# Projections moved between dense stretches and attention steps in a four-layer hybrid attention kernel

**Profiler page.** How to read it: one execution, slowest core, us unless ns; L and a number is a source line. 1 busy time by engine, 2 the same in 40 slices (tenths; PEclk the granted TensorE clock), 3 DMA queues, 4 the chain that set the end, 5 groups by cost and what they waited for, 6 DMA issues and landing times.

```text
span 3207.3 us, 70774 instructions; the slowest of 8 cores (3196.5 to 3207.3 us)
## 1 busy us (share of the span) xinstructions
PE 2936.0 (92%) x26768; PEld 1759.8 (55%) x26768; DVE 1617.7 (50%) x4057; ACT 2014.5 (63%) x2675; POOL 329.9 (10%) x512
## 2 busy tenths in 40 slices
PE   5989999998999999989999998999998879899896
PEld 3545666544566654456666454566655645556463
DVE  3355664534556545355564626555455443635445
ACT  3547888552788875268889435888845544546453
POOL 0122000001300000130000012100001111010100
PEclk8999999999999999999999999999999989999998
DMA  9512222325222122411223240211026847564451
GB/s 189 104 17 26 26 26 41 55 36 77 26 27 26 28 35 34 73 23 18 27 26 54 42 71 3 23 13 16 15 80 133 119 59 101 80 81 87 44 99 55
DMA packets 285354, 169.83 MB, mean 53 GB/s; under 512 B 168544, under 2 KB 276320, under 8 KB 282976
## 3 DMA queue, kind: packets, MB, share of 16 engines
q0 software_dynamic: 228544, 99.11, 26.1%
q1 hardware_dynamic: 56480, 66.20, 6.7%
HBM read 230.81 MB, written 33.55 MB: 82 GB/s over the span
## 4 chain that ended last, share of the span: by engine, by line
PE 72%; ACT 9%; DVE 8%; issue 6%; DMA 3%; POOL 1%; SPq 0%; another core or an unknown queue 0%; DVEq 0%; ACTq 0%; POOLq 0%
PE ps L641 34%; PE ps L1019 16%; PE ps L905 10%; PE ps L982 10%; ACT arena L1163 7%; DVE arena L1582 2%; DVE arena L1595 2%; DMA arena<-dfts 1%; DVE mixT L1582 1%; ACT arena L1167 1%; POOL arena L2178 1%; DVE xT L1582 1%; DMA wblk<-w_in 1%; PE ps L701 1%; PE ps L946 1%
## 5 line engine op out<-in xcount | busy, mean ns | idle before, releaser
L1163 ACT ACTIVATE arena<-ps 128x1024 bf16<-128x1024 f32 (+2 forms) x1430 | 1371.7, 1020 | 333.4 <-PE ps L982 277.3
L1019 PE MATMUL ps<-arena 128*128 128x129 bf16 (+1 forms) x11232 | 806.8, 219 | 48.5 <-ACT arena L1163 19.9
L1019 PEld LDWEIGHTS ps<-arena 128*128 128x128 bf16 x11232 | 616.9, 98 | 339.2 <-issue 336.3
L982 PE MATMUL ps<-arena 64*128 64x512 bf16 (+3 forms) x3168 | 513.1, 362 | 55.9 <-ACT arena L1163 28.2
L1582 DVE TENSOR_TENSOR arena<-arena 128x512 f32<-128x512 bf16 (+2 forms) x594 | 408.6, 691 | 108.4 <-ACT arena L1163 61.3
L905 PE MATMUL ps<-hT,wblk 128*128 128x512 bf16 x1536 | 392.6, 386 | 0.0
L1595 DVE COPY arena<-ps 128x387 f32<-128x387 f32 (+4 forms) x344 | 157.5, 500 | 362.5 <-PE ps L1019 327.7
L641 PE MATMUL ps<-hT,wblk 128*128 128x512 bf16 x1280 | 287.9, 387 | 25.2 <-DMA wblk<-w_in 14.9
L982 PEld LDWEIGHTS ps<-arena 64*128 64x128 bf16 x3168 | 144.8, 93 | 289.1 <-issue 212.7
L641 PE MATMUL ps<-wblk,hT 128*128 128x128 bf16 (+1 forms) x3584 | 281.1, 235 | 5.9 <-DVE arena L1939 3.5
L1595 DVE CAST arena<-ps 128x512 bf16<-128x512 f32 x176 | 121.4, 690 | 299.4 <-PE ps L905 179.9
(11 more groups left out here) (136 smaller groups left out, 2528.0 us busy)
## 6 DMA issues: line engine op xcount, KB each, us to landing
wblk<-w_ada POOLq DMA_DIRECT2D x20, 1024.0 KB, 9.1
wblk<-w_in POOLq DMA_DIRECT2D x76, 256.0 KB, 6.6
arena<-dfts SPq DMA_DIRECT2D x16, 1024.0 KB, 7.1
wblk<-w_in POOLq DMA_DIRECT2D x12, 1024.0 KB, 10.5
wblk<-w_out POOLq DMA_DIRECT2D x10, 1024.0 KB, 8.5
arena<-xs SPq DMA_DIRECT2D x16, 512.0 KB, 10.8
mixT<-w_in POOLq DMA_DIRECT2D x20, 256.0 KB, 6.2
ys<-arena SPq DMA_DIRECT2D x8, 512.0 KB, 8.3
```

The lines of the kernel that those rows point to most:

```text
L982: mm = pe.e.matmul(out=M.psum.ap[:, b0 + lane, col:col + n * 128], lhsT=KT[rows, j * 128:(j + 1) * 128], rhs=QT[rows, s.q0 + qt0 * 128:s.q ...
L1019: mm = pe.e.matmul(out=acc, lhsT=et[:, lane, col + t * 128:col + (t + 1) * 128], rhs=vv, start=bank not in begun, stop=s.last, skip_group_ ...
L1163: return act.e.activation(**kw).then_inc(M.act_wrote.up(name), 1)
```

**Old kernel.**

- median of 3 runs: 3212.88 us (3212.52 to 3604.65)
- the profiled execution: 3208.29 us, span 3207.3 us
- cores of the profile: 3196.5 to 3207.3 us, granted clock 0.971 to 0.974
- TensorE matmul busy: 2936.0 us (92%)
- ScalarE busy: 2014.5 us (63%)
- VectorE busy: 1617.7 us (50%)
- chain that ended last: PE 72%, ACT 9%, DVE 8%, issue 6%, DMA 3%

**Task.**

```python
def mixer_layer(x, shift, scale, gate, norm_g, w_in, lam, lam_init, diff_g, sink, w_f, w_out, ..., ctx=None):
    h = rms_norm(x, norm_g) * (1.0 + scale) + shift
    qa, ka, va, qbq, kbk, vbv, uc, z = split(h @ w_in)
    if ctx is None:
        oa = diff_attention(qa, ka, va, lam)
        ob = sink_attention(qbq, kbk, vbv, sink)
        new_ctx = (ka, va, kbk, vbv)
    else:
        k_all = concat([rope(ka), kc_a]); v_all = concat([va, vc_a])
        oa = diff_attention(rope(qa), k_all, v_all, lam)
        ob = banded_sink_attention(rope(qbq), rope(kbk), vbv, kc_b, vc_b, sink)
    oa = rms_norm(oa, diff_g) * (1.0 - lam_init)      # o = softmax(s0) v - lam * softmax(s1) v
    oc = fourier_mix(uc, w_f)
    mix = concat([oa, ob, oc]) * silu(z)
    return x + gate * (mix @ w_out), new_ctx
```

**Change tried.** In the sample path, the local attention's projections of blocks 2 and 3 (two q, one k, one v each, and their rotations) leave the dense stretch and are placed among the local steps, ahead of head 0's units; q and k of local attention are cut into three parts and its v into two. A new placement shares work by size over these steps. The waits ahead of a local job cover only the blocks that it reads. The local masks are made in two halves, with the modulation weights' load between them. A head's cached keys are turned at step 14 of its second block instead of step 10. In the prompt path, head 0's projections of block 0 go to the dense stretch (after local attention's of block 1), the others move up; output products take steps 16 to 18 as 4 + 2 + 2 instead of 3 + 2 + 3, the squares and statistics come one step earlier, and the eight norm pieces are spread over steps 20 to 23. In the prompt path VectorE scales a finished head (rstd) ahead of a step's units, no longer behind them and the sums.

```diff
--- before.py
+++ after.py
@@ -230,20 +230,26 @@
 
         u = []
         late = []
-        for b in range(self.nblk):
-            for a in (("q", 4, b), ("q", 5, b), ("k", 4, b)):
-                u.append(a)
-                u.extend(late)
-                late = [(a[0] + "r", a[1], a[2])]
+        for a in (("q", 4, 0), ("q", 5, 0), ("k", 4, 0), ("q", 4, 1), ("q", 5, 1), ("k", 4, 1)):
+            u.append(a)
+            u.extend(late)
+            late = [(a[0] + "r", a[1], a[2])]
         u.append(("v", 4, 0))
         u.extend(late)
-        u.extend(("v", 4, b) for b in range(1, self.nblk))
-        u.append(("ck", 4, 0))
+        u += [("v", 4, 1), ("ck", 4, 0)]
         return u
 
+    def late_units(self):
+
+        u = [("k", 4, 2), ("v", 4, 2), ("kr", 4, 2)]
+        u += [("q", 4, 2), ("q", 5, 2), ("qr", 4, 2), ("k", 4, 3), ("qr", 5, 2), ("v", 4, 3), ("kr", 4, 3)]
+        u += [("q", 4, 3), ("q", 5, 3), ("qr", 4, 3)]
+        return u
+
     def front_units(self, b):
 
-        return [("kv", 4, 2 * b), ("kv", 4, 2 * b + 1), ("q", 4, b), ("q", 5, b), ("kt", 4, b)]
+        first = [("kv", 0, 0), ("kv", 0, 1), ("q", 0, 0), ("kt", 0, 0)] if b else []
+        return [("kv", 4, 2 * b), ("kv", 4, 2 * b + 1), ("q", 4, b), ("q", 5, b), ("kt", 4, b)] + first
 
     def head_units(self, h):
         u = []
@@ -326,6 +332,9 @@
 
             slots = [s for s in self.steps[first:first + count] for _ in range(2 if s.last and self.sample else 1)]
             parts = [(u,) + p for u in units for p in self.parts_of(u)]
+            if self.sample:
+                place_window(parts, slots, end)
+                return
             mine = [t for t in turns if t[0] < end and t not in done]
             due = 0.0
             for n, s in enumerate(slots):
@@ -349,6 +358,32 @@
                 done.append(t)
                 put(self.steps[max(t[0], slots[-1].i)], (t[1], 0, 1, 1))
 
+        def size(part):
+            whole = {"q": 16, "k": 16, "v": 16, "mod": 8}.get(part[0][0], 1)
+            return whole * (part[2] - part[1]) / part[3]
+
+        def place_window(parts, slots, end):
+
+
+            mine = [t for t in turns if t[0] < end]
+            due = 0.0
+            for n, s in enumerate(slots):
+                due += (sum(size(p) for p in parts) - due) / (len(slots) - n)
+                if mine and s.i >= mine[0][0] and (not parts or parts[0][1] == 0):
+                    done.append(mine[0])
+                    put(s, (mine.pop(0)[1], 0, 1, 1))
+                    due -= 2
+                ended = 0
+                while parts and due >= size(parts[0]) / 2 and ended < 2:
+                    ended += parts[0][2] == parts[0][3]
+                    due -= size(parts[0])
+                    put(s, parts.pop(0))
+            for part in parts:
+                put(slots[-1], part)
+            for t in mine:
+                done.append(t)
+                put(self.steps[max(t[0], slots[-1].i)], (t[1], 0, 1, 1))
+
         def place_head(h, base):
 
 
@@ -358,7 +393,7 @@
                 parts = [(u,) + p for u in units for p in ([(0, 1, 1)] if b == 0 and u[0] == "v" else self.parts_of(u))]
                 for place, part in zip(places, parts):
                     at.setdefault(base + 18 * b + place, []).append(part)
-            at.setdefault(base + 18 + 10, []).append((("ck", h, 0), 0, 1, 1))
+            at.setdefault(base + 18 + 14, []).append((("ck", h, 0), 0, 1, 1))
             return at
 
         def place_mods(units, base):
@@ -367,7 +402,8 @@
         done = []
         mods = [("mod", n, 0) for n in self.mods]
         if self.sample:
-            place(self.head_units(0) + mods[0:1], 0, nw - 3, nw - 3)
+            head = self.head_units(0)
+            place(self.late_units() + head[0:1] + [("qr", 5, 3)] + head[1:] + mods[0:1], 0, nw - 3, nw - 3)
             at = {}
             for h in range(1, 4):
                 at.update(place_head(h, nw + (h - 1) * nd))
@@ -395,23 +431,26 @@
     def prompt_units(self):
 
         out = [[] for _ in self.steps]
-        for n, (h, b) in enumerate([(0, 0), (1, 0), (2, 0), (3, 0), (0, 1), (1, 1), (2, 1)]):
-            out[2 * n + 1] += [("kv", h, 2 * b), ("kv", h, 2 * b + 1)]
-            out[2 * n + 2] += [("q", h, b), ("kt", h, b)]
+        for at, h, b in ((1, 1, 0), (3, 2, 0), (5, 3, 0), (7, 0, 1), (9, 1, 1), (12, 2, 1)):
+            out[at] += [("kv", h, 2 * b), ("kv", h, 2 * b + 1)]
+            out[at + 1] += [("q", h, b), ("kt", h, b)]
         out[15] += [("kv", 3, 2), ("kv", 3, 3)]
         for d in range(8):
-            out[16 + (d > 2) + (d > 4)].append(("out", d, 0))
-        out[18] += [("sq", 0, 0)]
-        out[19] += [("q", 3, 1), ("sq", 1, 0)]
-        out[20] += [("kt", 3, 1), ("ss", 0, 0)] + [("nm", k, 0) for k in range(4)]
-        out[21] += [("nm", k, 0) for k in range(4, 8)]
+            out[16 + (d > 3) + (d > 5)].append(("out", d, 0))
+        out[17] += [("sq", 0, 0)]
+        out[18] += [("sq", 1, 0)]
+        out[19] += [("kt", 3, 1), ("q", 3, 1), ("ss", 0, 0)]
+        for k in range(8):
+            out[20 + k // 2].append(("nm", k, 0))
         return out
 
     def parts_of(self, u):
 
         if self.sample and 0 < u[1] < SIDE and u[0] in ("q", "k", "v"):
             return [(0, 1, 2), (1, 2, 2)]
-        if self.sample and u[1] == 0:
+        if self.sample and u[0] == "v" and u[1] == SIDE:
+            return [(0, 1, 2), (1, 2, 2)]
+        if self.sample and u[1] in (0, 4, 5):
             if u[0] in ("q", "k"):
                 return [(0, 3, 8), (3, 6, 8), (6, 8, 8)]
             if u[0] == "v":
@@ -967,9 +1006,11 @@
         QT, KT = bufs["head"][h]["QT"], bufs["head"][h]["KT"]
     else:
         QT, KT = bufs["QTb"][s.job[0] - 4], bufs["KTb"]
-    if s.first and s.job[0] < 5 and (not lay.sample or s.job[1] == 0):
+    if s.first and (lay.sample and (h == SIDE or s.job[1] == 0) or not lay.sample and s.job[0] < 5):
         mine = [u for u in lay.order if u[1] in ((h,) if h < 4 else (4, 5)) and u[0] in ("q", "k", "qr", "kr", "kt", "ck")]
         mine = [u for u in mine if not lay.shuffled(u) and (lay.sample or u[2] == s.job[1])]
+        if lay.sample and h == SIDE:
+            mine = [u for u in mine if u[2] <= (s.job[1] if u[0][0] == "q" else s.job[1] + 1)]
         wait_all(pe, M.act_wrote, [(g,) + u for u in mine if lay.by_act(u)])
         wait_all(pe, M.dve_wrote, [(g,) + u + (("add",) if u[0] in ("qr", "kr") else ()) for u in mine if not lay.by_act(u)])
     for lane in range(2):
@@ -996,9 +1037,11 @@
                 taker, name = (M.act_wrote, (g, "o0", s.job, 2)) if bank == 4 else (M.dve_wrote, (g, "o", s.job, 3))
             bk, sig, v = M.psum.open_bank(bank, (g, "O", s.job, bank), taker, name)
             emptied[bank] = (sig, v)
-        if s.job[0] < 5 and (not lay.sample or s.job[1] == 0):
+        if s.job[0] < 5 and (not lay.sample or h == SIDE or s.job[1] == 0):
             kind = "v" if lay.sample else "kv"
             mine = [u for u in lay.order if u[1] == h and u[0] == kind and (lay.sample or u[2] // 2 == s.job[1])]
+            if lay.sample and h == SIDE:
+                mine = [u for u in mine if u[2] <= s.job[1] + 1]
             if lay.sample:
                 wait_all(pe, M.act_wrote, [(g,) + u for u in mine if lay.by_act(u)])
                 wait_all(pe, M.dve_wrote, [(g,) + u for u in mine if not lay.by_act(u)])
@@ -1987,14 +2030,12 @@
             dve_close(M, dve, lay, s)
         elif s.last:
             dve_free(M, dve, lay, s)
-        for u in (s.rstd if lay.sample else []):
+        for u in s.rstd:
             dve_unit(M, dve, lay, u)
         for u in s.units:
             dve_unit(M, dve, lay, u)
         for s_, piece in s.sums:
             dve_sums(M, dve, lay, s_, piece)
-        for u in ([] if lay.sample else s.rstd):
-            dve_unit(M, dve, lay, u)
 
     for s in lay.steps:
         if s.i:
@@ -2166,9 +2207,9 @@
                 pool.e.dma_start(out=bufs["V1b"][:, lay.ntile + t, :, 0:64],
                                  in_=cv[l, rows, :].rearrange("p (a b) -> p a b", a=2)).then_inc(M.ctxv_loaded[s].up((g, h)), 16)
 
-    def cuts(lay):
-
-        for s in lay.steps:
+    def cuts(lay, first, end):
+
+        for s in lay.steps[first:end]:
             et = M.path_bufs(lay)["ET"][s.i % lay.net]
             for col, n, m0 in s.cuts:
                 pool.wait_ge(M.act_wrote, M.act_wrote.at((lay.tag, "E", s.i)))
@@ -2202,8 +2243,9 @@
             stage_begins(M, pool, (g, "fourier"))
             pool.wait_ge(M.dve_wrote, M.dve_wrote.at((g, "ones", 0)))
             context(lay, 0)
+            cuts(lay, 0, nw // 2)
             weights(ada)
-            cuts(lay)
+            cuts(lay, nw // 2, nw)
             weights(1)
             pool.wait_ge(M.psum_full, M.psum_full.at((g, "PV", nw - 1)))
             pool.wait_ge(M.dve_wrote, M.dve_wrote.at((g, "ones", 1)))
```

**Outcome.** The kernel now needs 0.77% less time.

The kernel after is 0.9923 times the kernel before (95% interval 0.9894 to 0.9951). Its profiled execution took 3185.78 us against 3208.29 us.

What follows compares the result with a forecast made beforehand. TensorE was taken to bound the kernel in the sample path. From 3212.9 us, 18 for local projections and 20 for the prompt came off, the turn counting zero: 3175 us, 8 in 10 between 3145 and 3202.

Steps and rivals of the forecast that it cites:

- The turn counted as zero: Sample heads' steps: turning the cached key at step 14 instead of 10 was counted as zero.
- Local projections among the steps: Sample local attention: of 14 us per layer moved from the front, 4 to 5 fill idle time, 18 us in all.
- The waits for GpSimd's masks: Sample local steps: more projection work per step gives ScalarE and GpSimd more time between steps; no separate size.
- Prompt: Prompt path: key/value pair in the dense front plus earlier tail, 5 us per layer, 20 us in all.
- head 0's projections in the dense stretch: Prompt front: one key/value pair with its q moved there saves about 4 us per layer.
- The 3.7 us stall behind a key/value pair: Prompt steps: TensorE waits from 2706.9 to 2710.6 for staging copies, casts and the exponential behind them.
- The tail: Prompt layer's end: outputs and sum start the norm chain 2 to 3 us sooner; two norm pieces take back 1 to 2.
- The strongest way to the other side: Moved local projections add waits and norm pieces delay gates: 3 us per layer on eight layers, 3237 us.

**Why the prediction was right in direction and wrong in its terms.**

**The main cause.** The prediction was 3175 us from 3212.9, a gain of 38 us; 0.9923 of the kernel before is 3188 us, a gain of 25. This gain of 0.8% comes first of all from the turn of the cached key of heads 1 to 3, at step 14 of their second block instead of step 10. At step 10 its 0.28 us copy out of PSUM stood in VectorE's queue behind a shuffle (0.45 us) and three rope operations (2.29 us); meanwhile the transpose of the finished head at step 13, which needs the same PSUM bank, held up TensorE by 1.25, 0.90 and 0.91 us in the three heads of a layer. With that one line alone changed in the kernel before, the heads' stretches of four layers took 1348.5 us instead of 1362.1, 13.6 us less, and no other stage moved by more than 1.4. With that one line taken back in the kernel after, it was 0.9963 times the kernel before instead of 0.9923, and these stretches took 1359.2 us instead of 1345.8. With the turn left at step 10 and only its copy given to ScalarE, the stretches took 1349.4 us. So the cause was the queue ahead of the copy; the shared bank only passed that delay on to TensorE.

**The turn counted as zero: the step that failed.** The prediction dismissed it in one sentence, as it removes no work and moves 0.28 us. Its price was in the trace of before all along: a wait of TensorE for VectorE three times a layer, 3.1 us in total. The length of a unit's own instructions says nothing of what stands ahead of its copy in another engine's queue.

**Local projections among the steps: right in kind, more than three times too large.** The prediction moved 14 us per layer out of the front, and let 4 to 5 of them fill idle time, 18 us in all. The front did shrink by 15.9 us in layer 1 (the rotations that moved along were not in the 14), but the steps grew by 13.8. TensorE's idle time in them fell only from 8.1 to 7.0 us. The idle time is not a pool into which any work sinks: part of it belongs to fixed places, such as the first scores and products behind the dense stretch (1.1 us before and 1.2 after, then 0.8 and 0.6 in both), where the new units do not stand. The waits for GpSimd's masks fell from 3.3 to 0.9 us in that layer, as foreseen, and those for VectorE from 2.9 to 0.3, but TensorE now waits 3.2 us for ScalarE's casts of units. Over four layers the dense and local stretches won 5.1 us; with the projections back in the front and the new placement kept they won nothing. In a second kernel with the same code in this part they took 383.8 us instead of 382.4, and in five with the old code 386.2 to 387.5, so the gain is 2.4 to 5.1 us.

**Prompt: too large by a factor of two or more.** The prediction had 20 us, 16 of them for head 0's projections in the dense stretch. Done alone, that gave 1.0011 (0.9996 to 1.0026): the front grew by 5.6 us and the steps shrank by 4.4. The 3.7 us stall behind a key/value pair was misread: the chain of waits runs through VectorE and ScalarE there, but TensorE worked through 2.6 of the 3.7 us on scores, products, a q projection and transposes, and was idle for only 1.1. Four such waits of 1.1 us did vanish from a layer, but others came in the steps left without projections: 6.5 us of TensorE waits in the steps before, 5.7 after. The tail went as forecast in direction: outputs to statistics 2.3 us sooner, and 2.3 us later behind them, where the forecast took back 1 to 2; in that layer it comes to nothing. The prompt part as a whole gave 0.9979 (0.9969 to 0.9990), 8.9 us by the stages; in two further kernels with the same prompt code the prompt took 758.0 and 756.9 us against 761.4, so it kept 3 to 9 us. Which of its smaller edits (the outputs, the norm pieces, the earlier scaling of a finished head) won what was not measured.

**The clock, a term that the prediction did not have.** TensorE's granted clock in the prompt fell from 0.940 of full speed (mean of eight cores) to 0.927 with head 0 alone and to between 0.924 and 0.932 in four kernels with the whole prompt part. Time multiplied by granted clock is an estimate of the time at full clock. It gives 715.2 to 716.1 us for three kernels with the old prompt code, 706.9 for head 0 alone and 700.1 to 701.6 for the four with the new one. So head 0 alone did about 9 us less and the whole part about 15 us less, and the clock took back 11 and 6 to 12 us of that. What made the clock fall is not shown.

**The sum.** By stages, 13.6 us for the turn, 2.4 to 5.1 for the local stretches and 3 to 9 for the prompt make 19 to 28. Measured were 25 us by the ratio (16 to 34 by its interval), 22.5 on the slowest core of the profile and 28.7 on the mean of its cores. The forecast of 38 us was made of 18, 20 and 0: two terms too large and one missed. That 3188 us lies inside the forecast's range of 3145 to 3202 is in good part luck, because the missed 13.6 us made up for part of what the other two terms had too much. The strongest way to the other side, new waits in the local steps, was half right: 3.2 us of waits for casts did appear in a layer, more than the 2.4 that the waits for masks fell, and only the shorter waits for VectorE left a gain.

**What to carry to other kernels.**

When two units share one PSUM bank, place the second behind the moment at which the first one's copy can really run, and read that moment from the queue of the engine that copies, not from the length of the copy. In a list of waits, a few small ones on one line that come back in each head are worth more than a large idle share: three waits of about 1 us per layer, twelve in the kernel, outweighed the 14 us per layer of projections that were moved. A step on the chain of waits through other engines is no idle time of TensorE until its own timeline shows a gap. Two profiles of one stage are compared with the granted clock beside the time: a saving can be there and be hidden by a lower clock. And before idle time is counted as room for moved work, name for each wait what ends it; a wait at a place where the moved work does not stand stays, and a moved unit that shares a bank or a casting engine brings its own.

**What the hardware showed that was not expected.**

The same instructions in the same order do not always take the same time. TensorE's granted clock falls for a few us to 1.2 GHz, the lower of its two levels, and the same prompt code took 752.5, 752.8, 756.9 and 758.0 us in four kernels. Multiplied by the granted clock (0.924 to 0.932) the four agree within 1.5 us, so two profiles of such a stage are compared by both numbers and not by the time alone. Where the clock falls is not mere chance either: the first pair of key/value projections in the second prompt layer took 5.2 us or more on all eight cores of the kernel before and of the kernel with head 0 alone, and 3.7 us on six cores and 4.7 on two of the kernel after. The page "TensorE: Matmul & The Clock Gate" of the Trainium skill, section "Part 1: The HAM clock gate (the "warmup" mystery)", describes this clock as one that activity releases and that idling withdraws. In the kernel before, core 2, it was 0.81 in the 9 us of that pair, after 16 us at 1.00 in which TensorE had been busy for 14.8, so these traces do not show what made it fall.
